# The last sixteen weight pieces of a hybrid decoder layer: one DMA queue or two

### What does this kernel compute?

```python
def hybrid_layer(x, mem, positions, ...):
    proj = rms_norm(x, norm_gain) @ w_in            # 1024 -> D_IN, split into q, k, v, gates, merge
    y_a = ...   # gated linear attention
    y_b = ...   # sparse attention
    mkv = (rms_norm(mem, mem_norm_gain) @ w_mem_kv) # memory keys and values
    mk, mq = rms_norm(mkv[keys]), rms_norm(mem_q)
    o = memory_attention(mq, mk, mkv[values])
    y_m = o.reshape(B, S, -1) * jax.nn.silu(mem_gate)

    branches = jnp.stack([y_a, y_b, y_m], axis=2)
    z = jnp.einsum('bscw,cwd->bscd', branches, w_branch)
    g = jax.nn.sigmoid(merge.reshape(B, S, N_BRANCH, D_MODEL))
    mixed = jnp.sum(g * z, axis=2)
    return x + mixed @ w_out
```

### What does the change do?

Of the sixteen pieces of `zm` and `out`, the eight with odd numbers are issued by ScalarE and no longer by SyncE. ScalarE has a DMA queue of its own. Its eight issues stand in its program behind ms_exp and ahead of ym_out, each with the same wait for its buffer. SyncE issues the even ones as before, and every piece keeps its buffer, its semaphore and its place in TensorE's order.

```diff
@@ ORDER["act"]
-        gate_exp.mgb mk_rstd.0 mk_copy.1 mk_square.1 mk_rstd.1 ms_exp ym_out acc_out out_copy
+        gate_exp.mgb mk_rstd.0 mk_copy.1 mk_square.1 mk_rstd.1 ms_exp
+        fetch.zm.1 fetch.zm.3 fetch.zm.5 fetch.zm.7 fetch.out.1 fetch.out.3 fetch.out.5 fetch.out.7 ym_out acc_out out_copy
@@
+FETCHED_BY_ACT = [TICKS.index(key) for step, key in PLAN["act"] if step == "fetch"]
@@
+        def weights(engine, tick):
+            job, s = TICKS[tick]
+            n = LEAD.get(job, 0)
+            dst, arrived = raw_piece(tick)[:, 0:n + 2 * NCOL], raw_sem(tick)
+            if tick >= RAW_SLOTS:
+                engine.wait_ge(piece_done.sem, piece_done.of(tick - RAW_SLOTS))
...
+            if PIECES[job] == 8:
+                engine.dma_start(dst, src[:, s, c0 - n:c0 + 2 * NCOL]).then_inc(arrived, 16)
...
         @block.sync
         def _(sp):
-            def weights(tick):
...
             for tick in range(NTICK):
                 for name in [name for name in LOADS if LOADS[name] == tick]:
                     loads[name]()
-                weights(tick)
+                if tick not in FETCHED_BY_ACT:
+                    weights(sp, tick)
...
+            def fetch(job, s):
+                weights(act, TICKS.index((job, s)))
```

More of the change, by code:

```diff
@@ L472, in layer @@
         block = ctx.enter_context(nc.Block())
+        def weights(engine, tick):
[4 more added lines that the diff above has]
+                engine.wait_ge(piece_done.sem, piece_done.of(tick - RAW_SLOTS))
+            if job.startswith("cmp"):
+                w1 = (io["w_cmp_k1"], io["w_cmp_v1"])[int(job[3])]
+                src = w1[0].rearrange("(c l) d f -> (l d) c f", l=2)[:, 4 * s:4 * s + 4, :]
+                engine.dma_start(dst.rearrange("p (c f) -> p c f", c=4), src).then_inc(arrived, 16)
+                return
+            if job in ("mk0", "mk1", "mv"):
+                w, c0 = io["w_mem_kv"][0], {"mk0": 0, "mk1": NCOL, "mv": D}[job]
+            elif job[0] == "z":
+                w, c0 = io["w_branch"][0, "abm".index(job[1])], 0
+            elif job == "out":
+                w, c0 = io["w_out"][0], 0
+            else:
+                w = io["w_in"][0]
+                c0 = {"kv0": C_NKV, "kv1": C_NKV + NCOL, "kv2": C_NKV + 2 * NCOL, "nq": C_NQ, "gqk": C_GQ,
+                      "gv": C_GV, "gg": C_GG, "ng": C_NGATE, "mq": C_MQ, "mg": C_MG, "mga": C_MERGE,
+                      "mgb": C_MERGE + D, "mgm": C_MERGE + 2 * D}[job]
+            src = w.rearrange("(k p) n -> p k n", p=P)
+            if PIECES[job] == 8:
+                engine.dma_start(dst, src[:, s, c0 - n:c0 + 2 * NCOL]).then_inc(arrived, 16)
+            else:
+                engine.dma_start(dst.rearrange("p (k n) -> p k n", k=2), src[:, 2 * s:2 * s + 2, c0:c0 + NCOL]
+                             ).then_inc(arrived, 16)
@@ L1152, in _ @@
                 alpha_log, decay_exp, cmp_out, cmp_gelu, cs_exp, s_exp, gate_exp, mem_rstd, mt_out, mk_copy, mk_square,
-                mk_rstd, mq_rstd, ms_exp, go_rstd, ym_out, acc_out, out_copy)}
+                mk_rstd, mq_rstd, ms_exp, go_rstd, ym_out, acc_out, fetch, out_copy)}
             loaded[0] = TABLE_SET[ACT.Exp]
```

### Where does the old version spend its time?

One profiled execution on the slowest core, in us unless ns is written; L12 is line 12 of the kernel. 1 busy time (PEld: TensorE's weight loads), 2 busy tenths in 40 slices (PEclk: granted clock), 3 DMA queues, 4 the chain that ended last, 5 costly groups with the idle time before them and its releaser, 6 DMA issues.

```text
span 268.4 us, 4440 instructions; the slowest of 8 cores (264.1 to 268.4 us)
## 1 busy us (share of the span) xinstructions
PE 226.0 (84%) x1834; PEld 134.1 (50%) x1834; DVE 63.1 (23%) x143; ACT 59.6 (22%) x145; POOL 22.8 (8%) x36
## 2 busy tenths in 40 slices
PE   1389987999999796999799999499999997946574
PEld 1164432567655352644266687297668664811121
DVE  2130030870052013020514932530010012220100
ACT  3340034740002034150333410421033022000000
POOL 3000005466000000000002300000000000000000
PEclk9999999999999998999999999959999999797575
DMA  5999999999999999999999999999999999999950
GB/s 121 311 306 327 310 318 309 321 321 313 317 278 274 307 328 314 316 322 324 346 340 292 309 298 312 364 296 322 326 314 325 341 292 325 311 336 347 325 207 28
DMA packets 29757, 81.15 MB, mean 302 GB/s; under 512 B 3904, under 2 KB 8728, under 8 KB 29737
## 3 DMA queue, kind: packets, MB, share of 16 engines
q1 hardware_dynamic: 29737, 80.87, 94.6%
HBM read 80.72 MB, written 0.13 MB: 301 GB/s over the span
## 4 chain that ended last, share of the span: by engine, by line
DMA 46%; PE 36%; SPq 11%; ACT 3%; DVE 2%; issue 1%; ACTq 0%; DVEq 0%
DMA raw<-in_w_in 18%; PE ps L630 11%; DMA raw<-in_w_branch 8%; DMA memx<-in_mem 8%; DMA raw<-in_w_out 7%; SPq L501 6%; PE ps L617 6%; PE ps L600 6%; DMA raw<-in_w_cmp_v 5%; PE ps L562 4%; PE ps L623 3%; ACT share_l L938 2%; SPq L503 1%; PE ps L705 1%; PE ps L613 1%
## 5 line engine op out<-in xcount | busy, mean ns | idle before, releaser
L623 PE MATMUL ps<-raw,xt 128*128 128x512 f32 x96 | 45.9, 622 | 4.8 <-DMA raw<-in_w_in 4.6
L600 PE MATMUL ps<-raw,xo 128*32 128x256 f32 x512 | 38.7, 398 | 11.6 <-DMA raw<-in_w_in 11.6
L623 PEld LDWEIGHTS ps<-raw,xt 128*128 128x128 f32 x96 | 18.2, 200 | 26.3 <-issue 25.6
L630 PE MATMUL ps<-xt,raw 128*128 128x256 f32 x128 | 30.2, 391 | 0.0
L600 PEld LDWEIGHTS ps<-raw,xo 128*32 128x32 f32 x512 | 13.2, 110 | 28.7 <-issue 14.1
L630 PEld LDWEIGHTS ps<-xt,raw 128*128 128x128 f32 x128 | 24.4, 195 | 5.6 <-issue 2.5
L617 PE MATMUL ps<-xt,raw 128*128 128x256 f32 x64 | 16.0, 392 | 0.0
L617 PEld LDWEIGHTS ps<-xt,raw 128*128 128x128 f32 x64 | 11.5, 189 | 2.8 <-issue 1.6
L1533 POOL TENSOR_TENSOR share_b<-share_c,vect 64x480 f32<-64x480 f32 x8 | 11.8, 1473 | 8.8 <-ACT share_c L1004 6.2
L937 ACT ACT_TABLE_LOAD x6 | 7.7, 1283 | 20.1 <-DVE share_k L1199 19.0
L600 PE MATMUL ps<-raw,yt_m 128*32 128x256 f32 x64 | 7.7, 567 | 4.4 <-DMA raw<-in_w_branch 3.8
(11 more groups left out here) (241 smaller groups left out, 265.4 us busy)
## 6 DMA issues: line engine op xcount, KB each, us to landing
raw<-in_w_in SPq DMA_DIRECT2D x76, 512.0 KB, 16.8
raw<-in_w_branch SPq DMA_DIRECT2D x24, 512.0 KB, 15.5
raw<-in_w_mem_kv SPq DMA_DIRECT2D x16, 512.0 KB, 16.0
raw<-in_w_in SPq DMA_DIRECT2D x8, 536.0 KB, 13.0
raw<-in_w_in SPq DMA_DIRECT2D x8, 520.0 KB, 14.2
raw<-in_w_out SPq DMA_DIRECT2D x8, 512.0 KB, 19.5
raw<-in_w_cmp_k SPq DMA_DIRECT2D x4, 512.0 KB, 12.4
raw<-in_w_cmp_v SPq DMA_DIRECT2D x4, 512.0 KB, 14.3
```

Source lines behind the costliest of these rows:

```text
L600: ins = pe.matmul(own_bank(job)[j * TO:(j + 1) * TO, 0:OC], st, w[:, j * OC:(j + 1) * OC], start=first, stop=last, skip_group_check=True)
L623: ins = pe.matmul(tall_bank(t), xt[:, 2 * s + d, t * P:(t + 1) * P], w[:, d, :], start=first and d == 0, stop=last and d == 1)
L630: ins = pe.matmul(o, w[:, d, m * P:(m + 1) * P], xt[:, 2 * s + d, :], start=first and d == 0 and m % 2 == 0, stop=last and d == 1, skip_gr ...
```

### What were the times without the change?

| | |
|---|---|
| time, median of 3 (lowest to highest) | 270.79 us (270.58 to 271.5) |
| the profiled execution: its own time | 270.34 us |
| span of its slowest core (of all: 264.1 to 268.4) | 268.4 us |
| PE busy | 226.0 us (84%) |
| ACT busy | 59.6 us (22%) |
| moved by DMA, mean rate | 81.15 MB, 302 GB/s |
| queue of the weights (q1), share of 16 engines | 94.6% |
| chain of waits: DMA, PE, SyncE's queue | 46%, 36%, 11% |
| a piece of w_out, median from issue to landing | 19.5 us |

### Did it help?

Slower: a run takes 0.86% more time than it did.

| | before | after |
|---|---|---|
| time, median of 5 | 271.17 us (270.58 to 271.53) | 273.37 us (272.72 to 273.99) |
| profiled execution: own time | 270.34 us | 272.72 us |
| its slowest core's span (all cores) | 268.4 us (264.1 to 268.4) | 270.7 us (263.9 to 270.7) |

The ratio is 1.0086, 95% interval 1.0057 to 1.0114: the change costs 2.2 us. In the last two batches of experiments many cores had a lower granted clock (0.80 to 0.86), with the kernel before too, so there only the dies with all four cores above 0.89 are compared.

What follows compares the result with a forecast made beforehand. It took DMA waits to bound the end, with only the order moving: zm late, then products, mix and an out burst, +4.1 us, about +1 at a higher clock, taken as +3, giving 273.8 us (269.6 to 278.5).

Steps and rivals of the forecast that it cites:

- DMA bounds the end, and a second queue brings no bytes sooner: Last 45 us: 39.6 us of the chain is DMA flights; SyncE's 1.65 us issues match landings, so its queue is full.
- The engines serve both queues in turn, so ScalarE's pieces overtake the backlog of SyncE's: From 226.0 us, ScalarE's zm.1, zm.3, zm.5 and later pieces pass SyncE's queued mv pieces, putting 5 to 11 us ahead.
- mv ends at 244 to 250 us: Last piece of mv, taken at 239.0 us before, comes at 244 to 250 because ScalarE's pieces go ahead of it.
- The sum, +4.1 us with a slow burst, about +1 with a fast one, taken as +3: Kernel's end: zm.6 lands near 257.5, then 1.5 us products, 2.2 mix and turn, 7.5 out burst; 268.7 against 264.6.
- The strongest way to the other side, a shorter tail of DMA through two queues: 250 to 264 us: two queues fill half of 5.5 us idle DMA, last piece lands earlier, 268.0 us; faster 0.13.
- That ScalarE as an issuer costs nothing itself: After ms_exp, ScalarE is free at 226.0 us and can issue at once; the sum has no term for its issuing.

### Why was the prediction right, and where its terms were off?

The change costs 2.2 us, 271.17 to 273.37 us (ratio 1.0086, 1.0057 to 1.0114). The main cause is the order in which the last weight pieces land. TensorE takes them in a fixed order: the last of mv (memory values), then zm (branch matrix), then out (output matrix). With the odd pieces of zm and out on ScalarE's queue, the odd pieces of out landed ahead of the even pieces of zm, so zm was through at 261.6 us in place of 253.0 on the slowest core, and all eight pieces of out were left as work behind the last wait for DMA. The order alone costs as much: one queue, SyncE's, with the odd pieces issued ahead of the even ones took the slowest core of a die from 273.6 to 276.0 us on average, and with all of out ahead of all of zm to 281.1 us (in a later batch, dies at the usual clock alone). By which path it makes the 2.2 us is shown in part. In both kernels the last piece landed at 262.4 us on the mean of the eight cores; behind it came 4.6 us before and 5.6 after, on the slowest core 4.9 and 6.2. So the work left behind the last landing accounts for 1.0 to 1.3 us in the one execution of each that was traced. The last landing of the slowest core was also 1.2 us later (264.6 against 263.4), and whether that is the change or the scatter between executions isn't shown.

**DMA bounds the end, and a second queue brings no bytes sooner: right.** The DMA engines moved 346 GB/s from 240 to 250 us before and 334 after, and both kernels had 0.61 of the engines busy from 250 to 264. The Trainium skill says the same in "DMA: Bandwidth & Descriptors", section "Issuing engines are not separate DMA queues": DMAs of several issuers run on the same 16 engines and interleave. These rates agree. One reading under this step was loose: the 1.65 us per issue of SyncE came from a row of 13.26 us for eight, which holds a wait of 1.4 us for a buffer; the step doesn't hang on it.

**The engines serve both queues in turn, so ScalarE's pieces overtake the backlog of SyncE's: right.** From 234 to 238 us SyncE's queue had 51.5% of the engines' time and ScalarE's 44.6%; from 246 to 250 it was 51.0% and 50.8%, in packets 197 and 173. That held where both queues had much waiting; with all sixteen pieces on ScalarE's queue, SyncE's backlog of mv got 45% from 230 to 234 us and 29% and 20% in the next two stretches of 4 us, as it ran out. That each DMA engine goes round the queues that have work, a packet at a time, is what the Trainium skill states in "DMA: Bandwidth & Descriptors", section "Queues, rings and completion order"; the trace agrees with its equal shares.

**mv ends at 244 to 250 us: about right.** Its last piece landed at 245.1 to 250.8 us on six of the eight cores, on the slowest at 249.3. On the two others ScalarE came to its issues 6 us or more later than on the rest, and mv landed at 238.1 and 238.7 (before the change at 236.4 to 240.4 over all eight). But that delay is not where the time went, though the prediction led up to the loss by it. With all sixteen pieces on ScalarE's queue, in their order, mv was as late (249.0 us) and the kernel took 271.67 us, ratio 1.001 (0.997 to 1.0049): TensorE worked zm off in one run of 5.08 us and was waiting for out again before the end.

**The sum, +4.1 us with a slow burst, about +1 with a fast one, taken as +3: right in size, by two terms that were off in opposite ways, which is luck in part.** zm was to be through at 259.0 (zm.6 landed at 257.5, and 1.5 us of products). It was through at 261.6: zm.6 landed at 259.6, and the piece before it in SyncE's queue, zm.4, at 258.4, with four pieces still to be multiplied then, in 3.25 us. The eight pieces of out were to take 7.5 us, at the 0.94 us that one had taken before. That figure was misread: in its row of 3.76 us for four, TensorE's weight loads had waited 0.55 and 0.99 us for pieces to land. Back to back at the lower clock (0.50, 1.2 GHz) a piece took 0.86 us, as the weight loads of zm show from 258.8 to 260.5 us, 0.43 us apart for half a piece, so the slow burst would have been 6.9 us. It took 3.66: TensorE had been busy nearly all the time from 256.35 to 261.6, and the granted clock was 1.00 (2.4 GHz) from 264 on, where before it was 0.62 from 250 to 264 and 0.50 behind that. 2.6 us more, 3.9 us less and 0.2 us less for the mix: out ended at 267.2 where 268.7 stood in the sum, against 264.6 before.

**The strongest way to the other side, a shorter tail of DMA through two queues: it did not come.** The tail from 250 to 264 us was as idle as before, the last piece landed no earlier (262.4 us on the mean of the cores in both kernels), and the last pieces were SyncE's alone: 179 packets of its queue and none of ScalarE's from 258 to 264.

**That ScalarE as an issuer costs nothing itself** was only implied. It holds: its last issue ended at 246.2 us, and its copy behind the eight issues began when TensorE released it, at 251.98. In the run with sixteen such issues no loss shows.

The break-even follows from the timelines of the slowest cores. Behind zm come 1.9 us of mix and turn and, at the full clock, 3.7 us of out; before, out ended at 264.6 us. So zm may end as late as 259.0 us without cost. Before it ended at 253.0; in the changed kernel, at 261.6, it was 2.6 us beyond, and out ended 2.6 us later. The other cores agree: the three with zm through at 260.0 to 261.6 ended out later than before, the three with zm through at 254.7 to 257.9 ended it 3.8 and 0.8 us earlier and 0.3 us later, though all six ended in the same burst. With zm alone on ScalarE it ended at 255.0, and the run ended on a wait for out as before. With out alone on ScalarE it ended at 261.1 and that kernel took 273.45 us, ratio 1.0121; there 7.5 us followed the last landing on the mean of the cores, 2.9 more than before, enough for the whole loss. Zm alone still cost 0.5% (1.0014 to 1.0082), which this account doesn't explain; that stays open. So does how far the order can be mended with two queues. A wait for the last but one piece of mv ahead of ScalarE's first issue brought the mean of the slowest core's span to within 0.9 us of the kernel before, and what follows the last landing to 4.3 us. A wait ahead of every issue let the even pieces of out go ahead of the odd ones of zm and the last piece be issued at 260.8 us, so that the last landing was 1.8 us later on the mean, and took 273.46 us.

### What carries over to other kernels?

A second DMA queue doesn't add bandwidth where the engines are already full; it gives its pieces about half of them at once, past everything that waits in the other queue. Ask of each piece that would overtake what it overtakes: pieces that are overtaken and needed sooner come late, and it costs only once the compute left behind the last of them exceeds the slack, which is why a late mv was free and a late zm was not. To keep a just-in-time stream in order, keep it in one queue.

### What did the runs show that I had not expected?

- A delay in front of a fixed stream can pay part of itself back through TensorE's clock. On the slowest core of the changed kernel pieces of zm took 0.86 us each back to back, at a granted clock of 0.50 (1.2 GHz, 258 to 260 us); behind them eight pieces of out, with products of the same shape, took 3.66 us together, 0.46 each, at 1.00 (2.4 GHz).
- It doesn't always: with out alone on ScalarE the same burst took 5.57 us, with a granted clock of 0.50 from 250 to 264 us and 0.73 from 264 to 270. There TensorE had taken the pieces of zm one at a time, with a wait ahead of most.
- How long an issue holds its engine differed by queue at the same moment. In the changed kernel SyncE's issue at 233.36 us took 3.44 us while ScalarE's at 233.79 took 0.34, and SyncE's queue had more waiting. With all sixteen pieces on ScalarE, its own issues took up to 2.54 us each. It was harmless: even there they ended at 248.5, ahead of the step behind them at 251.6.
